# Four reorderings in a hybrid decoder layer: a copy before a rounding, remainders later, four products open together, a weight load held for a gather

**Profiler page.** How to read it: one execution, slowest core, us unless ns; L and a number is a source line. 1 busy time by engine, 2 the same in 40 slices (tenths; PEclk the granted TensorE clock), 3 DMA queues, 4 the chain that set the end, 5 groups by cost and what they waited for, 6 DMA issues and landing times.

```text
span 1430.5 us, 19413 instructions
## 1 busy us (share of the span) xinstructions
PE 1321.7 (92%) x6398; PEld 1012.6 (71%) x6398; DVE 1040.6 (73%) x1301; ACT 776.2 (54%) x953; POOL 430.0 (30%) x321
## 2 busy tenths in 40 slices
PE   4896999999998799998997999999999999999986
PEld 2695789566554468888965888788888878887842
DVE  1547695669997735444487988898989989998927
ACT  3622341443234452221315888788888888888811
POOL 1200010012420000000001665566656666665610
PEclk9998999989999999999998999999999999999998
DMA  8224312003227052224317999999999999999856
GB/s 298 89 94 147 118 60 82 30 15 104 85 68 259 16 176 89 88 91 146 137 62 261 370 388 390 370 396 373 358 362 372 365 338 354 359 355 353 310 215 251
DMA packets 126617, 314.57 MB, mean 220 GB/s; under 512 B 24229, under 2 KB 61418, under 8 KB 118122
## 3 DMA queue, kind: packets, MB, share of 16 engines
q1 hardware_dynamic: 108282, 288.73, 55.8%
q0 software_dynamic: 18288, 25.21, 4.9%
HBM read 316.49 MB, written 38.80 MB: 248 GB/s over the span
## 4 chain that ended last, share of the span: by engine, by line
PE 64%; DMA 15%; DVE 8%; issue 5%; ACT 4%; POOL 2%; SPq 1%; POOLq 0%; DVEq 0%; ACTq 0%
PE bank L911 16%; PE bank L1306 9%; PE bank L916 8%; PE bank L1334 7%; DMA arena<-h_dram,tok_of 7%; PE bank L1310 5%; DMA ring<-in_exp_w_up 4%; PE bank L1293 3%; DMA ring<-in_w_in 2%; DVE arena L2118 2%; PE bank L1231 2%; PE bank L1375 1%; POOL tok_of L793 1%; DMA arena<-in_ada_w 1%; DVE top L2117 1%
## 5 line engine op out<-in xcount | busy, mean ns | idle before, releaser
L2372 DVE TENSOR_TENSOR ring_parts<-ring,arena_parts 128x2048 fp32r<-128x2048 f32 x186 | 422.9, 2289 | 59.5 <-ACT arena_parts L1698 57.7
L1698 ACT ACTIVATE arena_parts<-ring 128x2048 fp32r<-128x2048 f32 x186 | 355.4, 1931 | 39.0 <-DMA ring<-in_exp_w_up 36.6
L1306 PE MATMUL bank<-arena_parts,oTA_parts 128*128 128x512 f32 x496 | 200.0, 403 | 2.5 <-DVE oTC_parts L2388 1.5
L1306 PE MATMUL bank<-arena_parts,oTC_parts 128*128 128x512 f32 x496 | 194.5, 392 | 0.0
L1334 PE MATMUL bank<-arena_parts,oTB_parts 128*128 128x512 f32 x496 | 161.3, 407 | 5.1 <-DVE ring_parts L2372 5.1
L806 POOL DMA_INDIRECT y_dram<-arena,row_of x62 | 95.8, 1546 | 184.9 <-ACT arena L1725 181.4
L781 POOL DMA_INDIRECT arena<-h_dram,tok_of x61 | 133.2, 2184 | 54.5 <-POOL tok_of L793 51.0
L911 PE MATMUL bank<-hT_parts,ring_parts 128*128 128x512 f32 x344 | 141.7, 412 | 2.2 <-DVE arena L2060 1.8
L911 PE MATMUL bank<-x_parts,ring_parts 128*128 128x512 f32 x344 | 136.3, 396 | 0.0
L1418 ACT ACTIVATE ring_parts<-ring 128x2048 fp32r<-128x2048 f32 (+1 forms) x38 | 64.8, 1710 | 129.4 <-DMA ring<-in_w_in 82.0
L1310 PE MATMUL bank<-ring_parts,oTA_parts 128*128 128x512 f32 x496 | 133.5, 391 | 0.0
(11 more groups left out here) (420 smaller groups left out, 2214.7 us busy)
## 6 DMA issues: line engine op xcount, KB each, us to landing
ring<-in_exp_w_gate SPq DMA_DIRECT2D x124, 512.0 KB
ring<-in_exp_w_up SPq DMA_DIRECT2D x124, 512.0 KB
ring<-in_exp_w_down SPq DMA_DIRECT2D x62, 1024.0 KB
ring<-in_w_in SPq DMA_DIRECT2D x25, 1024.0 KB, 5.5
ring<-in_ada_w SPq DMA_DIRECT2D x16, 1024.0 KB, 5.7
arena<-in_ada_w SPq DMA_DIRECT2D x4, 2048.0 KB, 16.7
x<-in_x SPq DMA_DIRECT2D x2, 2048.0 KB, 12.4
ring<-in_w_o SPq DMA_DIRECT2D x4, 1024.0 KB, 5.1
```

What stands on the lines that cost most here:

```text
L1306: mm(out_gu, t[c][:, tile_cols(4 * k + j)], hi[:, :, j, :], start=(k == 0 and j == 0 and x_ == 0), stop=False)
L1698: A(w_hi[c][k], w_raw[c][k], ACT.Copy).then_inc(sem("gu_hi_ready" if k < 2 else "down_hi_ready"), 1)
L2372: v.tensor_tensor(w_lo[c][k], w_raw[c][k], w_hi[c][k].bitcast(F32), ALU.subtract).then_inc(sem("gu_lo_ready" if k < 2 else "down_lo_ready" ...
```

**Starting point.**

| | us |
|---|---|
| runs | 1432.97, 1429.77, 1423.10; median 1429.77 |
| profiled execution, its own time | 1432.45 |
| its span | 1430.5 |
| mean granted TensorE clock | 0.966 |
| TensorE busy | 1321.7 (92%) |
| VectorE busy | 1040.6 (73%) |
| ScalarE busy | 776.2 (54%) |

**Reference program.**

```python
mod = silu(c) @ ada_w + ada_b                       # b1, s1, g1, b2, s2, g2
h = rms(x) * (1 + s1) + b1
qa, ka, va, ga, ..., gates = split(h @ w_in)
ya = (head_rms(gla(qa, ka, va, log_a)) * silu(ga)) @ w_up_a
yb = dsa(...) @ w_up_b                              # top-128 keys, softmax over them
yc = (head_rms(mlstm(...)) * sigmoid(oc)) @ w_up_c
x = x + g1 * ((sig(g_a) * ya + sig(g_b) * yb + sig(g_c) * yc) @ w_o)
h = rms(x) * (1 + s2) + b2
idx, w = group_limited_top6(sigmoid(h @ router_w))
x = x + g2 * (sum_k w_k * expert[idx_k](h) + shared(h))
return rms(x)
```

**Change tried.**

1. Branch A: ScalarE copies the chunk `pb0` before it rounds a gate weight, and both gate weights are rounded, and their remainders taken, one level later for the first of them (levels 2 and 3 instead of 1 and 3).
2. Attention of branch B: VectorE takes the remainders of `wg0` and `wu0` in the last of its rounds (n = 7), between the normalised weights and the copy of the output, instead of at the end of round 5.
3. Output projection: the first four products (column quarter 0, the four row tiles) are open together; the first six of eight input blocks are multiplied for all four, then the last two.
4. Experts: SyncE's loads of unit 1's gate and up weights wait until unit 0's rows have been gathered. VectorE does the first shared product and the first remainder of unit 0 before the sums of the routing weights.

```diff
@@ -641,6 +641,7 @@
             for k in range(3):
                 load_piece(e, 0, k)
             sp.wait_ge(sem("products_done"), len(products))
+            sp.wait_ge(sem("xg_loaded0"), 16)
             e1 = sp.value_load(uexp[0:1, 1:2], min_val=0, max_val=E - 1)
             for k in range(2):
                 load_piece(e1, 1, k)
@@ -1185,7 +1186,29 @@
                     b = begin(f"mr{n}")
                     pe.wait_ge(sem("diag_ready"), n + 1)
                     end(mm(b[:, :], ones[:, :], cond_merge[n % 2], start=True, stop=True))
-            pe.wait_ge(sem("mT_lo_ready"), 8)
+            def first_rows():
+
+                hi, lo = hi_view("wo0", 8, 256), lo_view("wo0", 8, 256)
+                pe.wait_ge(sem("mT_lo_ready"), 6)
+                split_wait(pe, "wo0", "hi_split")
+                split_wait(pe, "wo0", "lo_split")
+                parts = []
+                for i in range(TT):
+                    parts.append(begin(f"wo{i}0"))
+                    for j in range(6):
+                        mm(parts[i][:, 0:256], mT_hi[:, j, tile_cols(i)], hi[:, j, :], start=(j == 0), stop=False)
+                        mm(parts[i][:, 0:256], mT_lo[:, j, tile_cols(i)], hi[:, j, :], start=False, stop=False)
+                        mm(parts[i][:, 0:256], mT_hi[:, j, tile_cols(i)], lo[:, j, :], start=False, stop=False)
+                pe.wait_ge(sem("mT_lo_ready"), 8)
+                for i in range(TT):
+                    for j in (6, 7):
+                        mm(parts[i][:, 0:256], mT_hi[:, j, tile_cols(i)], hi[:, j, :], start=False, stop=False)
+                        mm(parts[i][:, 0:256], mT_lo[:, j, tile_cols(i)], hi[:, j, :], start=False, stop=False)
+                        ins = mm(parts[i][:, 0:256], mT_hi[:, j, tile_cols(i)], lo[:, j, :], start=False, stop=(j == 7))
+                    end(ins)
+
+            first_rows()
+
             def out_rows(i, q):
 
                 b = begin(f"wo{i}{q}")
@@ -1214,7 +1237,7 @@
                     ins = mm(b[:, 0:E], hT[:, j, tile_cols(i)], rw[:, j, :], start=(j == 0), stop=(j == 7))
                 end(ins)
 
-            for i, q in wo_order():
+            for i, q in wo_order()[TT:]:
                 out_rows(i, q)
             for i in range(3):
                 turn_h2(i)
@@ -1472,12 +1495,12 @@
                 else:
                     act.wait_ge(sem("products_done"), number["kd1"] + 1)
                 A(decay, arg[l % 2], ACT.Exp).then_inc(sem("E_ready"), 1)
+                if l == 1:
+                    keep_condition("pb0", cond[0])
+                if l in (2, 3):
+                    split_hi(f"w_ga{l - 2}")
                 if l == 2:
                     keep_condition("pb1", cond[1])
-                if l in (1, 3):
-                    split_hi(f"w_ga{l // 2}")
-                if l == 1:
-                    keep_condition("pb0", cond[0])
                 if l >= 4:
                     out_gate(l - 4)
             out_gate(3)
@@ -1947,8 +1970,8 @@
                 if 1 < l < 6:
                     level_arg(l + 1)
                 level_merge(l - 1)
-                if l in (1, 3):
-                    split_lo(f"w_ga{l // 2}")
+                if l in (2, 3):
+                    split_lo(f"w_ga{l - 2}")
             level_merge(6)
             level_merge(7)
             split_lo("w_qkc0")
@@ -2145,6 +2168,10 @@
                         dve.wait_ge(sem("L_ready"), e + 1)
                         v.tensor_reduce(nmax[:, h:h + 1], L[e % 2][:, 0:N], AX, ALU.max, negate=True
                                         ).then_inc(sem("nmax_ready"), 1)
+                if n == 7:
+                    dve.wait_ge(sem("lo_split"), splits.index("wg0"))
+                    split_lo("wg0")
+                    split_lo("wu0")
                 if n >= 0:
                     i, g = divmod(n, 2)
                     b = done(dve, f"ol{i}{g}")
@@ -2154,10 +2181,6 @@
                                   ).then_inc(sem("ol_ready"), 1)
                 if n in range(1, 6):
                     further_columns(n + 2)
-                if n == 5:
-                    dve.wait_ge(sem("lo_split"), splits.index("wg0"))
-                    split_lo("wg0")
-                    split_lo("wu0")
 
 
             dve.wait_ge(sem("oTB_ready"), 4)
@@ -2356,25 +2379,25 @@
             for i in range(TT):
                 ins = v.tensor_tensor(picked[:, i], onehot[:, i], score[:, i:i + 1, :].to_broadcast([P, TOPK, E]), ALU.mult)
             link(ins)
+            shared_act(0)
+            def weights_lo(u, c, k):
+
+                if k < 2:
+                    dve.wait_ge(sem("gu_hi_ready"), 2 * u + k + 1)
+                else:
+                    dve.wait_ge(sem("down_hi_ready"), u + 1)
+                v.tensor_tensor(w_lo[c][k], w_raw[c][k], w_hi[c][k].bitcast(F32), ALU.subtract
+                                ).then_inc(sem("gu_lo_ready" if k < 2 else "down_lo_ready"), 1)
+
+
+            weights_lo(0, 0, 0)
             link(v.tensor_reduce(wk[:, :, 0:TOPK], picked, AX, ALU.add))
             link(v.tensor_reduce(wsum, wk[:, :, 0:TOPK], AX, ALU.add))
             link(v.reciprocal(wsum, wsum))
             for i in range(TT):
                 ins = v.tensor_scalar(wk[:, i, 0:TOPK], wk[:, i, 0:TOPK], wsum[:, i:i + 1], 2.5, ALU.mult, ALU.mult)
             link(ins)
-            shared_act(0)
-            def weights_lo(u, c, k):
-
-                if k < 2:
-                    dve.wait_ge(sem("gu_hi_ready"), 2 * u + k + 1)
-                else:
-                    dve.wait_ge(sem("down_hi_ready"), u + 1)
-                v.tensor_tensor(w_lo[c][k], w_raw[c][k], w_hi[c][k].bitcast(F32), ALU.subtract
-                                ).then_inc(sem("gu_lo_ready" if k < 2 else "down_lo_ready"), 1)
-
-
-            for k in range(2):
-                weights_lo(0, 0, k)
+            weights_lo(0, 0, 1)
             shared_act(1)
 
             dve.wait_ge(sem("table_ready"), 1)
```

More of the change, by code:

```diff
@@ L2358, in _ @@
             link(ins)
[L2359 to L2364, removed]
             shared_act(0)
@@ L2373, in weights_lo @@
                                 ).then_inc(sem("gu_lo_ready" if k < 2 else "down_lo_ready"), 1)
-            for k in range(2):
-                weights_lo(0, 0, k)
+            weights_lo(0, 0, 0)
+            link(v.tensor_reduce(wk[:, :, 0:TOPK], picked, AX, ALU.add))
+            link(v.tensor_reduce(wsum, wk[:, :, 0:TOPK], AX, ALU.add))
+            link(v.reciprocal(wsum, wsum))
+            for i in range(TT):
+                ins = v.tensor_scalar(wk[:, i, 0:TOPK], wk[:, i, 0:TOPK], wsum[:, i:i + 1], 2.5, ALU.mult, ALU.mult)
+            link(ins)
+            weights_lo(0, 0, 1)
             shared_act(1)
```

**Forecast.** The prediction took the kernel as a chain of stages, each edit priced by the wait ending last in its stage. Gains of 8, 3.5, 5 and 0 summed to 16.5 us, 15 kept: 1414.5 us, range 1404 to 1425.

**After the run.** Faster: a run takes 1.7% less time than it did.

| | before | after |
|---|---|---|
| median of the runs, us | 1429.16 (4 runs) | 1404.72 (4 runs, 1402.10 to 1406.41) |
| ratio, 95% interval | 1 | 0.983 (0.9801 to 0.9859) |
| profiled execution: its own time, span, us | 1432.45, 1430.5 | 1406.41, 1404.6 |
| mean granted TensorE clock | 0.966 | 0.975 |
| TensorE, VectorE, ScalarE busy, us | 1321.7, 1040.6, 776.2 | 1310.3, 1040.2, 778.2 |

The work is the same (19413 instructions in both); what fell is waiting, and time at half clock.

A forecast was written before the change was run, and what follows sets the result against it.

The forecast's parts named there:

- Branch A: Level scores and first gate projection: copying pb0 first starts the projection at 124 to 126 instead of 133.19; 8 us taken.
- the first level would start some 10 us earlier: Branch A, level 0: with the copy first it starts near 111.5 instead of 121.53, some 10 us earlier.
- and its remainder taken by VectorE, about 4 us more plus merges in between: First gate projection: w_ga0 landed at 119, then rounding, remainder and merges put its start at 124 to 126.
- the strongest case against a gain: Experts never catch up on unit 1's held weights, about 10 us, and VectorE's merges delay the first gate projection: about 1430 us.
- The attention: Branch B's attention: two remainders leave the chain, where they stood 3.43 us; 3.5 us gained, perhaps 4 to 5.
- The output products: Output projection: 72 matmuls fill TensorE's single 5.1 us wait for the last merged rows' remainder; 5 us gained.
- The experts' start: Experts' first turn follows the second shared product on VectorE and 1.11 us of issue; work only reordered, so 0 gained.
- the feared loss of some 10 us: Expert stage: its DMA, nearly always busy, never catches up on the hold of unit 1's weights, about 10 us.
- a sum of 16.5 us: Whole kernel: the gains of 8, 3.5, 5 and 0 us for the four edits added up.
- the discount: Whole kernel: most of the gain carries through stages paced by their predecessors, so 15 us of 16.5 is kept.

**Why the forecast held in direction and fell short in size.**

The main cause of the gain of 24 us (ratio 0.983, 0.9801 to 0.9859) is the reordering in branch A (edit 1): steps that the score levels need no longer stand behind a rounding that waits for a 1 MB gate weight. Two kinds of steps stood there. TensorE's first score level needed a bank whose only reader, a copy of 0.58 us on ScalarE, stood behind the rounding: before, the copy ran at 120.81 although its product was done by 108.9; after, it runs at once. The third level needed ScalarE's exponential and VectorE's products, which stood behind the same rounding and its remainder. With this edit alone the kernel took 1415.73 us against 1426.44, ratio 0.9918 (0.9886 to 0.9949). With only the copy moved it took 1424.85 us, ratio 0.9973 (0.9945 to 1.0), and the stretch up to the first gate product fell by 3.8 us instead of 11.6. So the larger part comes with the rounding and the remainder one level later; that move was not run by itself.

Point by point, as the prediction had it:

- Branch A was forecast at 8 us, from the copy going first; the stretch up to the first gate product fell from 75.3 to 63.8 us, so 11.6. That the first level would start some 10 us earlier held: its products began at 108.77 instead of 121.53, of which 2.9 us came from a shorter start of the kernel. Two steps failed. The first is that the first gate product needs its weight landed, rounded "and its remainder taken by VectorE, about 4 us more plus merges in between". It needs only the rounded part: its first 16 matmuls use that alone, and the remainder is made while they run. With the edit alone the weight landed at 114.22, the rounding took 1.92 us, and the product began at 116.30, before VectorE's merges ended at 116.43; so the merges did not hold it back either, which was part of the strongest case against a gain. The second is that the forecast gave the whole 8 us to the copy and put nothing on the rounding and remainder one level later, although the copy alone brought only 3.8 us. The levels' half clock, of which the prediction saw the pace, also went: over the first three levels the granted clock rose from 0.80 to 1.00.
- The attention was forecast at 3.5 us, perhaps 4 to 5; it fell from 35.1 to 31.2 us. VectorE had spent 3.43 us on the remainders and 0.76 us waiting for the rounding ahead of them; both are gone from that place. That step held.
- The output products were forecast at 5 us for the wait of 5.1; the stage fell from 64.9 to 57.8 us, so 7.1. The mis-sized term is the wait without what followed it. The weight load waited 5.1 us, but the matmuls stood for 4.3; the 5.3 us behind ran at a granted clock of 0.50, which by these numbers cost some 2.6 more. The two make up 6.9 of the 7.1. Now TensorE is busy throughout at 1.00. The whole change without this edit took 1412.99 us and had the wait and the low clock back. The Trainium skill, TensorE: Matmul & The Clock Gate, section "What's actually happening", says that a hardware block sets the clock by how busy TensorE has been; this stretch agrees (0.50 behind the wait, 1.00 without it).
- The experts' start was forecast at 0, and is 0: from the last routing product to the first turn 15.42 us before and after. Unit 1's weights are issued only 0.35 us later against that turn, so the feared loss of some 10 us had nothing to grow from. The expert loop took 1.2 us longer than before, but with the output products put back it took 612.5 us, 3 less than before, and two profiles of the kernel before differ by 3.3 us; no loss can be read from that.
- Of a sum of 16.5 us the prediction kept 15. The three stages alone came to 22.7 us in the traces, so the forecast fell short by its terms, above all the 8 and the 5, before any discount. Whether the discount was right stays open: outside these stages 7 us fell and some 4 were given back, in stages that no edit was shown to change. 1404.72 us lies at the lower end of the range from 1404 to 1425.

The remaining 3 us of the 25.9 between the two profiled spans belong to no edit that was shown. The start came out 2.9 us shorter and the routing stage 4.1, in unchanged code, and some 4 us of smaller losses offset part of that. The routing stage ran at half clock over some 7 us in five of eight profiles, and two profiles of the same kernel (the kernel before with the output products changed) fell on either side, so its 4.1 us can't be credited to the change. The size of the output products' edit in the end time is also less certain than in its stage: alone it gave ratios of 0.9991 (0.997 to 1.0011) and 0.9938 (0.9906 to 0.997), and taking it out of the whole change moved the ratio from 0.983 to 0.9911. Two profiles of it alone show 5 and 8 us lost, much of it at low clock, in code ahead of the edit, which may be why; both are of executions longer than the median. The attention's and the experts' edits were not run alone. The 4 us of the attention are read from the traces: its stage took 31.2 and 29.5 us in the two with the edit and 35.1 to 35.8 in the six without. The ratios with branch A's edit alone (0.9918) and with all but the output products' (0.9911) are too close and too wide to confirm them in the end time.

**What to carry to other kernels.**

Where an engine works in program order, look for short operations that free a shared buffer and stand behind one that waits for a transfer: moving the copy ahead and the waiting rounding, with its remainder, back by one level was worth 12 us here, while moving the copy alone gave a third of that in its stage. Price a wait of TensorE together with the time at half clock behind it. When a product uses its operands one after the other, ask which of them its first instruction needs, not which the product needs.

**What the runs showed of the hardware.**

The low clock follows a kernel more closely than its code explains. The stretch of branch C up to the index product took 146.3 and 146.2 us in two profiles of the kernel before, 151.2 and 151.2 in two profiles of the kernel with only the output products changed, whose code up to there is the same, 147.9 to 148.0 in three others, and 146.2 in the kernel after; the granted clock over it was 0.95 before and 0.92 in one of those with 151.2. What sets this is open: no run here varied it on purpose. In the routing stage TensorE was busy 7.65 of the 9 us from the stage's start in the kernel before, and 7.65 of 9 us after; yet before the granted clock fell within them (0.86 over the last 4) and was 0.50 for the next 6.7 us, and after it stayed at 1.00.
